# Output projection of the backward pass in one-bank halves, scores' product ahead of the read-outs, gate product on GpSimd

**Profiler page.** One profiled execution on the slowest core, in us unless ns is written; L12 is line 12 of the kernel. 1 busy time (PEld: TensorE's weight loads), 2 busy tenths in 40 slices (PEclk: granted clock), 3 DMA queues, 4 the chain that ended last, 5 costly groups with the idle time before them and its releaser, 6 DMA issues.

```text
span 1325.0 us, 26739 instructions; the slowest of 8 cores (1308.3 to 1325.0 us)
## 1 busy us (share of the span) xinstructions
PE 1105.7 (83%) x9319; PEld 816.1 (62%) x9376; DVE 637.2 (48%) x1241; ACT 575.6 (43%) x1147; POOL 430.0 (32%) x434
## 2 busy tenths in 40 slices
PE   0349888898988798897648778799999999999996
PEld 0238767787655455454445555577686868778683
DVE  3348767887563445445656757432222323223231
ACT  2367656676555464555445655322121312212120
POOL 1616756876532200100124445022231212223102
PEclk9979989999999899898879999999999999999999
DMA  9875885441599766623587876401010100101000
GB/s 295 222 235 176 207 218 181 153 169 64 123 145 151 113 143 114 138 62 108 153 277 246 279 258 197 204 4 64 1 65 1 64 33 33 65 1 64 1 33 32
DMA packets 47266, 168.78 MB, mean 127 GB/s; under 512 B 5280, under 2 KB 13088, under 8 KB 44192
## 3 DMA queue, kind: packets, MB, share of 16 engines
q1 hardware_dynamic: 40656, 126.81, 28.7%
q0 software_dynamic: 4752, 24.53, 13.1%
q10 hardware_dynamic: 1728, 15.73, 3.6%
HBM read 162.06 MB, written 46.82 MB: 158 GB/s over the span
## 4 chain that ended last, share of the span: by engine, by line
PE 61%; DMA 11%; issue 9%; DVE 8%; ACT 6%; POOL 3%; SPq 1%; ACTq 0%; DVEq 0%; POOLq 0%
PE psum L929 23%; PE psum L951 11%; PE psum L626 6%; DMA x<-xp 4%; PE psum L879 3%; PE psum L606 2%; PE psum L714 2%; DVE cv L1377 2%; PE psum L701 2%; PE psum L609 2%; DMA m_t<-m 2%; DMA qT_s<-qT_own 2%; POOL xs L1786 2%; PE psum L745 1%; ACT cv L1054 1%
## 5 line engine op out<-in xcount | busy, mean ns | idle before, releaser
L929 PE MATMUL psum<-hfT,Wfi 128*128 128x256 bf16 x2816 | 311.2, 273 | 3.1 <-DVE hfT L1690 3.1
L929 PEld LDWEIGHTS psum<-hfT,Wfi 128*128 128x128 bf16 x2816 | 274.9, 98 | 36.8 <-issue 3.8
L1726 DVE TENSOR_TENSOR gu<-psum,sg 128x256 bf16<-128x256 f32 x176 | 73.9, 423 | 208.1 <-ACT sg L1289 206.2
L1289 ACT ACTIVATE sg<-psum 128x256 f32<-128x256 f32 x176 | 66.4, 382 | 238.5 <-PE psum L929 238.1
L1786 POOL TENSOR_SCALAR xs<-x,st 128x1024 f16<-128x1024 f32 x55 | 161.7, 2941 | 9.7 <-POOL st L1780 9.7
L951 PE MATMUL psum<-Wfo,gu 128*128 128x512 bf16 x688 | 151.1, 379 | 0.8
L626 PE MATMUL psum<-hT,Wk 128*128 128x258 bf16 x1024 | 129.9, 282 | 9.2 <-DVE cv L1380 6.8
L951 PEld LDWEIGHTS psum<-Wfo,gu 128*128 128x128 bf16 x704 | 68.9, 98 | 81.3
L626 PEld LDWEIGHTS psum<-hT,Wk 128*128 128x128 bf16 x1024 | 100.8, 101 | 25.5 <-issue 10.0
L592 PE MATMUL psum<-ident_h,xs 128*128 128x128 f16 x512 | 42.5, 231 | 75.3 <-POOL xs L1786 53.1
L1937 POOL TENSOR_TENSOR xb<-tt,xb 128x1024 f32<-128x1024 f32 x12 | 28.2, 2348 | 226.5 <-DVE tt L1749 226.5
(11 more groups left out here) (245 smaller groups left out, 1843.2 us busy)
## 6 DMA issues: line engine op xcount, KB each, us to landing
x<-xp SPq DMA_DIRECT2D x67, 512.0 KB, 5.4
wm<-w_mod SPq DMA_DIRECT2D x32, 512.0 KB, 4.9
wfi_s<-w_fi POOLq DMA_DIRECT2D x16, 704.0 KB, 17.9
Wfi<-wfi_s ACTq DMA_DIRECT2D x8, 1408.0 KB, 9.5
xb<-xp SPq DMA_DIRECT2D x16, 512.0 KB, 5.0
out<-oo SPq DMA_DIRECT2D x16, 512.0 KB, 2.9
x_s<-xb SPq DMA_DIRECT2D x13, 512.0 KB, 5.7
Wfo<-wfo_s SPq DMA_DIRECT2D x2, 2816.0 KB, 14.9
```

What stands on the lines that cost most here:

```text
L929: ins = pe.matmul(banks[m % 4][:, half * 256:(half + 1) * 256], lhsT=Wfi[kc][:, c0:c0 + 128], rhs=hfT_ring[gi % 2][:, kc, :], start=(kc == ...
L1726: dve.tensor_tensor(out=gu[f], in0=banks[m % 4][:, 256:512], in1=sg_ring[m % 3], op=ALU.mult).then_inc(s_gu, 1)
```

**Starting point.**

| what | value |
|---|---|
| time, median of 3 runs | 1333.87 us (1327.04 to 1335.98) |
| span of the profiled execution, slowest core | 1325.0 us |
| spans of the eight cores in it | 1308.3 to 1325.0 us |
| busy in 700 to 750 us (50 us) | PE 40.72, DVE 36.38, ACT 29.60, POOL 23.41 us, clock 0.99 |
| busy in 750 to 800 us (50 us) | PE 37.45, DVE 31.67, ACT 28.15, POOL 21.74 us, clock 0.93 |
| busy in 800 to 850 us (50 us) | PE 37.13, DVE 29.56, ACT 27.66, POOL 17.12 us, clock 0.97 |
| POOL L1786, TENSOR_SCALAR 128x1024 f16 out of f32, 55 times | 2941 ns each |
| DVE L1664, gate product 128x512 f32, 15 times in 700 to 840 us | 919 ns each |
| DVE L1683, read-out of the projection 128x1024 f32, 15 times in 700 to 840 us | 1215 ns each |

**Task.**

```python
hmix = rms_norm(x, g_norm1) * (1.0 + scale1) + shift1
proj = hmix @ w_in
q_a, k_a, v_a, q_m, k_m, v_m, o_m, gates = jnp.split(proj, IN_SPLITS, axis=-1)
att = rms_norm(banded_attention(...), g_attn_out)
...
# mlstm_chunkwise, per chunk of 128, forward and (flipped) backward
sc = jnp.einsum('bchtd,bchsd->bchts', qc, kc) * dw
num = einsum('bchts,bchsv->bchtv', sc, vc) + inter[..., None] * einsum('bchtk,bchkv->bchtv', qc, c_prev)
den = jnp.sum(sc, axis=-1) + inter * einsum('bchtk,bchk->bcht', qc, n_prev)
hout = num / jnp.maximum(jnp.abs(den), jnp.exp(-m_t))[..., None]
...
h_m = rms_norm(h_fwd + h_bwd, g_mlstm_out.reshape(N_HEADS_M, HEAD_DIM_M))
h_m = (jax.nn.sigmoid(o_m) * h_m.reshape(b, s, M_W))
mix = jnp.concatenate([att, h_m], axis=-1) @ w_out
x = x + gate1 * mix
hff = rms_norm(x, g_norm2) * (1.0 + scale2) + shift2
gte, up = jnp.split(hff @ w_ffn_in, 2, axis=-1)
x = x + gate2 * ((jax.nn.silu(gte) * up) @ w_ffn_out)
return rms_norm(x, g_final)
```

**Modification.** The output projection of a chunk is no longer one event with a pair of banks, but two events of 512 columns, each in a single bank of the "X" ring, which it now shares with S and hT; VectorE reads each half by itself. In `order_b` the scores' product S comes ahead of Rf and Rb, hT ahead of ScalarE's exponential of bq, which is an event of its own (qe). The product of the gate with h moves from VectorE, where it was part of Rb, to GpSimd as event hg, behind kvb and ahead of sq and rs; so that it is a plain product, GpSimd adds one to the tanh of the gate before that is stored (eight additions of 128x1024 f32 while the own positions are scanned), and the store waits for it. Waits and counts follow; those hunks are cut.

```diff
--- before.py
+++ after.py
@@ -19,7 +19,7 @@
 NFC = DFF // 128
 NG = 67
 WV = 552
-NO_PSUM = ("cf", "dg", "wo", "endA", "hs", "sq", "rs", "fs", "fx")
+NO_PSUM = ("qe", "hg", "cf", "dg", "wo", "endA", "hs", "sq", "rs", "fs", "fx")
 ROWS = (1, 2, 0) + tuple(range(3, NT))
 LN_HALF = math.log(0.5)
 LN_E = math.log(0.25 / math.sqrt(128.0))
@@ -148,10 +148,10 @@
                 mixed = mixed[m:]
     assert att == [("po", NT - 1), ("aT", NT - 2), ("aT", NT - 1)]
     back = order_b()
-    rest = [("kt", 15, 0), ("po", NT - 1), ("kvf", 12), ("kt", 15, 1), back[0], ("kvf", 13), ("aT", NT - 2), back[1], ("kvf", 14),
-            back[2], ("cf", 15), ("aT", NT - 1), back[3], back[4], ("wo", 6), back[5], ("wo", 7), ("endA",)]
-    L, back = L + rest, back[6:]
-    return L + back
+    rest = [("kt", 15, 0), ("po", NT - 1), ("kvf", 12), ("kt", 15, 1), ("E", 15), ("kvf", 13), ("aT", NT - 2), ("bq", 15), ("qe", 15),
+            ("kvf", 14), ("S", 15), ("cf", 15), ("aT", NT - 1), ("kvb", 15), ("E", 14), ("wo", 6), ("bq", 14), ("qe", 14), ("wo", 7),
+            ("endA",)]
+    return L + rest + [key for key in back if key not in rest]
 
 
 def order_b():
@@ -163,15 +163,19 @@
         if n + 2 < NT:
             L.append(("hs", n + 2))
         if n >= 0:
-            L.append(("bq", n))
+            L += [("bq", n), ("S", n)]
         if 0 <= n + 1 < NT:
             L += [("Rf", n + 1), ("Rb", n + 1)]
+        if n + 2 < NT:
+            L.append(("hT", n + 2))
         if n >= 0:
-            L.append(("S", n))
+            L.append(("qe", n))
         if n + 2 < NT:
-            L += [("hT", n + 2), ("op", n + 2)]
+            L += [("op", n + 2, 0), ("op", n + 2, 1)]
         if n >= 0:
             L.append(("kvb", n))
+        if 0 <= n + 1 < NT:
+            L.append(("hg", n + 1))
         if n == -1:
             L.append(("fs", 1))
         if 0 <= n + 1 < NT:
@@ -436,7 +440,7 @@
     at(z3_mark)
     dg2 = M.tile("dg2", [128, 8, 128], F32)
 
-    SINGLE = ("hx", "xt", "kt", "kv", "gt", "gc", "go", "sp", "aT", "S", "hT")
+    SINGLE = ("hx", "xt", "kt", "kv", "gt", "gc", "go", "sp", "aT", "S", "hT", "op")
     ev = Events(order_a(), SINGLE)
     A_KINDS = ["hx", "xt", "v", "k", "q", "kt", "kv", "gt", "gc", "kvh", "kava", "qa", "o", "go", "sp", "sc", "po", "aT", "kvf"]
     B_KINDS = ["bq", "E", "S", "kvb", "Rf", "Rb", "hT", "op"]
...
@@ -869,15 +873,16 @@
 
             def op(key):
                 k = k_of(key[1])
+                half = key[2]
                 b = open_(ev, key)
-                pe.wait_ge(s_wout, 8)
-                pe.wait_ge(s_at[k % 3], 16 * (k // 3 + 1))
-                for half in range(2):
-                    for kc in range(8):
-                        if half == 0 and kc == 4:
-                            pe.wait_ge(s_rd["hT"], k + 1)
-                        ins = pe.matmul(b[:, half, :], lhsT=mixT_ring[k % 3][:, kc, :], rhs=Wout[kc][:, half * 512:half * 512 + 512],
-                                        start=(kc == 0), stop=(kc == 7))
+                if half == 0:
+                    pe.wait_ge(s_wout, 8)
+                    pe.wait_ge(s_at[k % 3], 16 * (k // 3 + 1))
+                for kc in range(8):
+                    if half == 0 and kc == 4:
+                        pe.wait_ge(s_rd["hT"], k + 1)
+                    ins = pe.matmul(b, lhsT=mixT_ring[k % 3][:, kc, :], rhs=Wout[kc][:, half * 512:half * 512 + 512],
+                                    start=(kc == 0), stop=(kc == 7))
                 ins.then_inc(s_mm["op"], 1)
 
             def ft(key):
...
@@ -916,7 +922,8 @@
                 ins.then_inc(s_mm["xt"], 1)
 
             pe.wait_ge(s_wfi, 16 * 8)
-            pe.wait_ge(s_rd["op"], NT)
+            for kind in ("E", "bq", "Rf", "Rb", "kvb"):
+                pe.wait_ge(s_rd[kind], NT)
             for gi in range(NT // 2):
                 pe.wait_ge(s_rd["xt"], 64 + 2 * gi + 2)
                 for f in range(NFC):
@@ -1178,14 +1185,14 @@
                 act.wait_ge(s_rd["aT"], NT)
                 act.sem_inc(s_endA, 1)
 
-            def bq(key):
+            def qe(key):
                 k = k_of(key[1])
                 act.wait_ge(s_mm["bq"], k + 1)
                 if k:
                     act.wait_ge(s_qt, k)
                 else:
                     act.wait_ge(s_mm["g1"], 1)
-                act.activation(out=qe_t.rearrange("p (a b) d -> p a (b d)", a=2), in_=pairs[ev.slot[key]], func=AF.Exp,
+                act.activation(out=qe_t.rearrange("p (a b) d -> p a (b d)", a=2), in_=pairs[ev.slot[("bq", key[1])]], func=AF.Exp,
                                bias=lnq).then_inc(s_rd["bq"], 1)
                 if k in (0, 1, 3, 5, 7, 9):
...
@@ -1657,12 +1664,6 @@
                     ins = dve.scalar_tensor_tensor(out=hf_t[:, h, :], in0=b[:, h // 2, h % 2, 0:128], scalar=dn[:, 4 + h:5 + h],
                                                    in1=hf_t[:, h, :], op0=ALU.mult, op1=ALU.add)
                 ins.then_inc(s_rd["Rb"], 1)
-                dve.wait_ge(s_rd["Rb"], k + 1)
-                dve.wait_ge(s_th[k % 2], 16 * (k // 2 + 1))
-                if k:
-                    dve.wait_ge(s_hg, k)
-                dve.scalar_tensor_tensor(out=hg_t.rearrange("p h d -> p (h d)"), in0=thl_ring[k % 2], scalar=1.0,
-                                         in1=hf_t.rearrange("p h d -> p (h d)"), op0=ALU.add, op1=ALU.mult).then_inc(s_hn, 1)
 
             def kvb(key):
                 k = k_of(key[1])
@@ -1676,11 +1677,12 @@
 
             def op(key):
                 k = k_of(key[1])
-                q = 8 + k
-                dve.wait_ge(s_mm["op"], k + 1)
-                dve.wait_ge(s_xb[q % 3], 16 * (q // 3 + 1))
-                xv = xb_ring[q % 3].rearrange("p (a b) -> p a b", a=2)
-                dve.tensor_tensor(out=xv, in0=pairs[ev.slot[key]], in1=xv, op=ALU.add).then_inc(s_rd["op"], 1)
+                q, half = 8 + k, key[2]
+                dve.wait_ge(s_mm["op"], 2 * k + half + 1)
+                if half == 0:
+                    dve.wait_ge(s_xb[q % 3], 16 * (q // 3 + 1))
+                xv = xb_ring[q % 3][:, 512 * half:512 * half + 512]
+                dve.tensor_tensor(out=xv, in0=singles[ev.slot[key]], in1=xv, op=ALU.add).then_inc(s_rd["op"], 1)
 
             def ft(key):
                 c = key[2]
...
@@ -1803,7 +1805,12 @@
             def kv(key):
                 if key == ("kv", 9, 0):
                     pool.wait_ge(s_gemv, 48)
-                    pool.dma_start(out=EB, in_=ebt).then_inc(s_eb, 16)
+                    pool.dma_start(out=EB, in_=ebt).then_inc(s_cB, 16)
+
+            def o(key):
+                u, i = key[1:]
+                pool.wait_ge(s_rd["o"], 2 * u + i + 1)
+                pool.tensor_scalar(out=tho_ring[i], in0=tho_ring[i], scalar1=1.0, scalar2=None, op0=ALU.add).then_inc(s_th1, 1)
 
             def sc(key):
                 n, kb = key[1:]
@@ -1893,6 +1900,15 @@
                     pool.wait_ge(s_rd["kvf"], 15)
                 pool.tensor_tensor(out=tmpb, in0=Cb_ring[k % 2], in1=bc(dec[:, n, 4:8].unsqueeze(2), [128, 4, 129]), op=ALU.mult).then_inc(s_tmpf, 1)
 
+            def hg(key):
+                k = k_of(key[1])
+                pool.wait_ge(s_rd["Rb"], k + 1)
+                pool.wait_ge(s_th[k % 2], 16 * (k // 2 + 1))
+                if k:
+                    pool.wait_ge(s_hg, k)
+                pool.tensor_tensor(out=hg_t.rearrange("p h d -> p (h d)"), in0=thl_ring[k % 2],
+                                   in1=hf_t.rearrange("p h d -> p (h d)"), op=ALU.mult).then_inc(s_hn, 1)
+
             def rs(key):
                 k = k_of(key[1])
                 st = hst_ring[k % 2]
...
@@ -1990,7 +2006,7 @@
 
             def o(key):
                 u, i = key[1:]
-                sp.wait_ge(s_rd["o"], 2 * u + i + 1)
+                sp.wait_ge(s_th1, 2 * u + i + 1)
                 sp.dma_start(out=th_s[2 * u + i], in_=tho_ring[i]).then_inc(d_th[i], 16)
 
             def aT(key):
...
```

More of the change, by code:

```diff
@@ L475, in build_program @@
         s_ini = sem("consts_set")
-        s_eb = sem("eb_loaded")
+        s_th1 = sem("gate_plus_one")
         s_w = {k: sem("weights_" + k) for k in ("k", "v", "own")}
@@ L740, in sc @@
                 pe.wait_ge(s_rd["kvh"], 1)
-                pe.wait_ge(s_eb, 16)
+                pe.wait_ge(s_cB, 16)
                 cs = slice((n % 4) * 128, (n % 4) * 128 + 128)
@@ L807, in E @@
                     pe.wait_ge(s_rd["sp"], 4)
-                    pe.wait_ge(s_cB, 32)
+                    pe.wait_ge(s_cB, 48)
                 for e in range(8):
@@ L898, in _ @@
             for kind in B_KINDS:
-                pe.wait_ge(s_mm[kind], NT)
+                pe.wait_ge(s_mm[kind], ev.total[kind])
             pe.sem_inc(s_endB, 1)
@@ L908, in ftr @@
                     pe.wait_ge(s_rd["hT"], NT)
+                    pe.wait_ge(s_rd["op"], 2 * NT)
                 else:
@@ L1234, in hT @@
                 if k >= 3:
-                    act.wait_ge(s_mm["op"], k - 2)
```

(15 more changed lines are left out.)

**Predicted.** The prediction took a longer loop through GpSimd to set the pace: about 6.6 us over some 12 chunks, less about 1 us from split read-outs, so plus 5 to 6 us, 1339 us, range 1324 to 1354.

**Effect.** New time over old: 1.0103, so slower.

The changed kernel takes 1346.64 us (median of 5 runs) against 1331.17 us for the kernel before in the same set. Their ratio is 1.0103, with a 95% interval of 1.0074 to 1.0133: slower by about 13.7 us. Some executions of these kernels had one die at a lower clock; they are in the medians and not in the ratios, so a ratio is the better number of the two.

The account below looks back on a forecast made before the run.

Parts of the forecast that it names:

- a cost of the additions of 11.8 us: Eight GpSimd additions of one: strongest way to slower, half of their 23.5 us beside a 9.7 us loop, 1354 us.
- a loop through GpSimd: Way back: the change closes an in-order loop, about 9.5 us with hand-overs, about 0.55 us more per chunk, 6.6 us.
- the gate product: GpSimd's loop on the way back: estimated 1.05 us, from the state's row of nearly the same size.
- GpSimd's 3.82 us of idle time: Kernel before, way back: GpSimd idle before the query product, waiting for ScalarE's exponential, so not the limit.
- the attention's small norms: GpSimd work that the eight additions might hold up, costing half of their 23.5 us.
- The split read-outs: At the tail of the way back: they give back about 1 us.
- TensorE's estimated 8.0 us a chunk: Way back: TensorE's shortened loop could bring chunks to 8.0 us; if GpSimd's loop hides behind the rest, 1322 us.

**Why the prediction was right in its direction and short in its sum.**

The prediction was 1339 us with a range of 1324 to 1354 us; the kernel took 1346.64 us. It forecast a change within 1% as likeliest, and the measured slow-down is 1.03% (0.74 to 1.33%), just past that line. As a change it forecast plus 5 to 6 us, and 13.7 us were measured, more than twice as much. That the time still lies in the range is in part luck: the upper end came from a cost of the additions of 11.8 us that the runs don't show.

**The main cause was foreseen.** The prediction said that the change closes a loop through GpSimd, which runs in program order: exponential, query product, state, gate product, power, scaling, transposes, copy, next exponential; and that this longer loop sets the pace. It does, and this is why the kernel is slower: in the changed kernel a chunk takes 9.79 us against 8.98 before, and twelve chunks cost 9.7 us. It takes two parts of the change together: with the gate product alone put back on VectorE chunks take 9.00 us (a collision of VectorE with GpSimd keeps them from the 8.4 us that the loop's other terms add up to), with the exponential alone put back ahead of the transposes 8.51 us, and the kernel before with the gate product alone moved to GpSimd keeps its 8.98 us. The projection's halves, which share two single banks with the scores and the transposes, are not the cause: in the first two of these kernels they stay as the change has them. With the gate product done twice on GpSimd a chunk grows by 1.43 us, where the second product adds 1.45. The prediction took GpSimd's 3.82 us of idle time as a sign that GpSimd was not the limit before. The conclusion held, but idle time doesn't show it: in the changed kernel GpSimd waits 3.96 us a chunk and its loop is the limit. What shows it is the kernel before with the product moved, where a chunk grew by nothing.

**The size of the loop was short by 0.3 us.** The prediction closed it in about 9.5 us. The term that was mis-sized is the gate product: taken as 1.05 us from the state product, which has nearly as many elements, it took 1.27 us, and 1.36 us from start to start. The other terms with their hand-overs took 8.41 us, where about 8.5 was forecast. So twelve chunks cost 9.7 us and not 6.6.

**A stall that came back was not counted.** The kernel before loses 4.3 us (mean of its cores; some lose nothing) in one place of the way back, where the load of the gate's tanh lands late on a queue that first waits for a store. Its chain of waits there (start, duration, what ran):

```profile
761.43 11.63 DMA x_s<-xb
...
777.64 9.80 DMA thl<-th_s
```

In all three kernels with chunks of 9.78 us or more (changed, without additions, gate product twice) the stall is 0.4 to 0.6 us. That gives back 3.9 of the 9.7 us. That slower chunks leave the queue time is the likely reason, but it was not tested by itself: no run changed the queue alone.

**The additions of one were left out of the sum.** They stood only in the sentence on how it could end slower, at half of their 23.5 us, by way of the attention's small norms. Without them the changed kernel was some 2.4 us faster, and with the gate product on VectorE in both cases leaving them out gave 3.6 us. In both pairs the intervals overlap, so a cost of 2 to 4 us is likely and not shown. A path for it is seen in the chain of waits of the changed kernel: the store of the gate waits for the addition, and the loads of the output weights stand behind that store on the queue. That the norms were held up is not shown.

**The tail went the other way.** The split read-outs were to give back about 1 us; the stretch from the last query product to the feed-forward part grew by 1.0 us. With the gate product wholly back on VectorE and the read-outs still split it was 0.6 us shorter than before, and in the four other kernels that have the product on GpSimd it was 0.7 to 2.3 us longer. So the split can have given back its part, and the product on GpSimd seems to have cost more.

**TensorE's estimated 8.0 us a chunk was never seen.** With the exponential put back ahead of the transposes, and with the product put back on VectorE, GpSimd's loop was still the limit, at 8.51 and 9.00 us a chunk. At 8.51 a loop through TensorE was close behind: ScalarE's step that waits for TensorE ended within 0.1 us of the moment when GpSimd's result let the scaling start. How short TensorE's loop would be alone no run shows.

The sum by the profiled executions is 9.7 (twelve chunks) - 3.9 (stall) + 4.7 (later start of the way back) + 4.1 (its first three chunks) + 1.0 (tail) = 15.6 us later at the start of the feed-forward part, beside 13.7 us in the timed runs. The 4.7 us and the 4.1 us, for which the prediction had no term, rest on one execution of each kernel. What they are was not settled: without the additions the 4.1 us are 2.0, so the additions may be half of them.

**What to carry to other kernels.**

When work moves to an engine that is idle, ask what that idle time waits for. Here GpSimd stood idle for 3.8 us of each chunk before the change and for 4.0 us after it, but both times it waited for a result that hung on its own work of the chunk before. So the idle time is not room for more work; only the slack of the loop is. With the gate product on GpSimd and the exponential ahead of the transposes the loop took 8.51 us. Less the product's 1.36 us, an estimated 7.2 us is left for the loop in the kernel before, whose chunks took 8.98: 1.8 us of slack. The product alone fitted into it, and the product together with transposes and copy (another 1.28 us, 9.79 less 8.51) did not. Add up every loop that runs through an in-order engine, from start to start with the hand-overs, once with the order before and once with the order after: a step moved to another engine and a step moved up in another engine's order can each be harmless and cost only together.

**What the runs showed of the hardware.**

- Two engines slow each other here. With the gate product back on VectorE (two inputs in SBUF) it fell beside GpSimd's query product and took 1.76 us (median) in place of 0.70, and GpSimd's state product behind it 1.49 us in place of 1.05. In two turns of the kernel with the product wholly back on VectorE, GpSimd's query product ended at 759.61 and 768.60, and the gate products, started at 758.60 and 766.95, ended at 760.16 and 769.15. Both ended 0.55 us after the other engine was through, so they got hardly anything done before. The Trainium skill, SBUF — State Buffer, section "SBUF: two separate sides", calls the port pair that both engines share an exclusive lock: a GpSimd instruction that reads SBUF and a VectorE instruction with two SBUF inputs don't share it, the one that starts first holds it for its whole length. The trace agrees to within 0.15 us, by the times above.
- The same product took 1.27 us on GpSimd and 0.70 us on VectorE (median in the kernel before, with the addition in it), for 128x512 f32. The Trainium skill, GPSIMD Engine Reference, section "Key points", puts VectorE at about twice the speed for elementwise work; 1.8 times is what this case shows.
- Two GpSimd products of nearly the same size differ: 1.27 us for 512 elements of two plain f32 operands, 1.05 us for 516 where the second operand is repeated along the row. No run here tells whether the repeat is the reason.
